# GpSimd makes the low parts of 11 of the last 36 weight tiles

## The edit

The list of tiles whose low part GpSimd makes was empty; it now has 11 tiles. The helpers that read the list are in both kernels: GpSimd's `lo_part` does the same subtraction, VectorE's returns at once for a tile in the list, and each reader waits on the semaphore of the engine that makes the tile.

```diff
-POOL_LO = []
+POOL_LO = [42, 46, 50, 53, 56, 59, 62, 65, 69, 72, 74]
```

## What the kernel has to compute

```python
h = rmsnorm(x, g_pre)
qa, ka, va, fa, za, qb, kb, vb, zb, ga, gb = jnp.split(h @ w_in, cuts, axis=-1)
...
u_a = (o_a.reshape(N, L, A_WIDTH) * jax.nn.silu(za)) @ w_br_a
u_b = (o_b.reshape(N, L, B_OUT_WIDTH) * jax.nn.silu(zb)) @ w_br_b
merged = jax.nn.sigmoid(ga) * u_a + jax.nn.sigmoid(gb) * u_b
x = x + rmsnorm(merged @ w_out, g_post)
x = x + jax.nn.sigmoid(x @ w_ple_gate) * rmsnorm(p_i @ w_ple, g_ple)
```

## Where the time went without the edit

| what | value |
|---|---|
| time, median of 3 runs | 252.9 us (251.87 to 255.47) |
| time of the profiled execution | 253.08 us |
| its span, slowest of 8 cores | 251.2 us (248.9 to 251.2) |
| busy: PE / VectorE / ScalarE / GpSimd | 93% / 66% / 52% / 15% |
| chain that ended last, by engine | PE 57%, VectorE 26%, ScalarE 5%, issue 4%, DMA 4% |
| of it the low parts (VectorE, line 1121) | 13% |
| low parts of whole tiles | 75, 89.2 us in all, 1220 ns each |
| high parts (ScalarE, line 942) | 75, 76.7 us in all, 1051 ns each |

### Its profile

One profiled execution on the slowest core, in us unless ns is written; L12 is line 12 of the kernel. 1 busy time (PEld: TensorE's weight loads), 2 busy tenths in 40 slices (PEclk: granted clock), 3 DMA queues, 4 the chain that ended last, 5 costly groups with the idle time before them and its releaser, 6 DMA issues.

```text
span 251.2 us, 3757 instructions; the slowest of 8 cores (248.9 to 251.2 us)
## 1 busy us (share of the span) xinstructions
PE 232.5 (93%) x1418; PEld 174.3 (69%) x1418; DVE 164.9 (66%) x297; ACT 129.9 (52%) x196; POOL 37.1 (15%) x51
## 2 busy tenths in 40 slices
PE   7699999898999999899999999997979996997994
PEld 6489849846895969596979969964652653553573
DVE  1597897977437523922394768559941699769792
ACT  3777288236227333732470267463916295394841
POOL 2032089000000029294000000000000030000000
PEclk9998999999999999999998999999997998798599
DMA  4997849999914927999999949958580259999101
GB/s 94 287 281 291 254 107 323 178 191 303 290 28 147 254 90 230 252 237 208 155 224 303 318 154 262 310 192 244 175 215 36 86 144 271 357 319 187 17 0 43
DMA packets 17286, 50.60 MB, mean 201 GB/s; under 512 B 4673, under 2 KB 4933, under 8 KB 17124
## 3 DMA queue, kind: packets, MB, share of 16 engines
q1 hardware_dynamic: 14852, 43.12, 59.8%
q0 software_dynamic: 2128, 7.20, 12.3%
q10 hardware_dynamic: 288, 0.04, 0.1%
HBM read 49.38 MB, written 3.32 MB: 210 GB/s over the span
## 4 chain that ended last, share of the span: by engine, by line
PE 57%; DVE 26%; ACT 5%; issue 4%; DMA 4%; SPq 3%; DVEq 0%; ACTq 0%
PE pj L586 41%; DVE w_lo L1121 13%; DMA xT<-in_xT 4%; ACT w_hi L942 3%; SPq L449 2%; PE tr L815 2%; PE tr L923 2%; PE sc L776 1%; PE tr L752 1%; PE sc L775 1%; PE tr L764 1%; PE tr L796 1%; DVE probT L1269 1%; PE tr L599 1%; PE sc L786 1%
## 5 line engine op out<-in xcount | busy, mean ns | idle before, releaser
L1121 DVE TENSOR_TENSOR w_lo<-w_raw,w_hi 128x1024 fp32r<-128x1024 f32 x75 | 89.2, 1220 | 26.2 <-ACT w_hi L942 25.9
L942 ACT ACTIVATE w_hi<-w_raw 128x1024 fp32r<-128x1024 f32 x75 | 76.7, 1051 | 26.2 <-PE pj L586 22.5
L586 PE MATMUL pj<-h_hi,w_hi 128*128 128x258 f32 (+2 forms) x224 | 64.9, 290 | 1.1 <-DVE w_lo L1151 1.1
L586 PE MATMUL pj<-h_hi,w_lo 128*128 128x258 f32 (+2 forms) x224 | 63.6, 284 | 0.0
L586 PE MATMUL pj<-h_lo,w_hi 128*128 128x258 f32 (+2 forms) x224 | 63.4, 283 | 0.0
L586 PEld LDWEIGHTS pj<-h_hi,w_hi 128*128 128x128 f32 x224 | 43.3, 193 | 4.1 <-issue 1.5
L586 PEld LDWEIGHTS pj<-h_lo,w_hi 128*128 128x128 f32 x224 | 43.4, 194 | 0.0
L586 PEld LDWEIGHTS pj<-h_hi,w_lo 128*128 128x128 f32 x224 | 43.3, 193 | 0.0
L586 PE MATMUL pj<-w_hi,h_hi 128*66 128x512 f32 x72 | 28.9, 401 | 1.0 <-DVE w_lo L1121 1.0
L586 PE MATMUL pj<-w_hi,h_lo 128*66 128x512 f32 x72 | 28.4, 395 | 0.0
L586 PE MATMUL pj<-w_lo,h_hi 128*66 128x512 f32 x72 | 28.3, 393 | 0.0
(11 more groups left out here) (298 smaller groups left out, 332.2 us busy)
## 6 DMA issues: line engine op xcount, KB each, us to landing
w_raw<-in_w SPq DMA_DIRECT2D x75, 512.0 KB, 6.7
xT<-in_xT SPq DMA_DIRECT2D x8, 257.0 KB, 7.7
out_buf<-in_buf POOLq DMA_DIRECT2D x6, 256.0 KB, 11.4
out_buf<-in_buf POOLq DMA_DIRECT2D x3, 254.0 KB, 11.5
toep<-gen_dram POOLq DMA_DIRECT2D x4, 176.0 KB, 10.7
w_raw<-in_w SPq DMA_DIRECT2D x2, 256.0 KB, 7.3
kv_buf<-in_buf POOLq DMA_DIRECT2D x2, 256.0 KB, 5.5
x_own<-in_xo POOLq DMA_DIRECT2D x1, 264.0 KB, 5.4
```

Source lines behind the costliest of these rows:

```text
L586: ins = mm(out, lhs[a], rhs[b], start=first and i == 0, stop=last and i == 2)
L942: af(hi_of(n)[:, :], raw(n)[:, :], ACT.Copy).then_inc(S["hi"], 1)
L1121: V.tensor_tensor(lo_of(n)[:, :], raw(n)[:, :], hi_of(n)[:, :].bitcast(F32), ALU.subtract).then_inc(S["lo_v"], 1)
```

## Timing with the edit

Slower: a run takes 1.5% more time than it did.

With 11 low parts on GpSimd the kernel takes 257.35 us (median of 4 runs, 256.54 to 257.71) against the 252.9 us of before. The ratio is 1.0151, with a 95% interval of 1.0099 to 1.0204: slower by 1.5%, about 3.8 us. (The ratio is that of the means, 257.24 over 253.41 us.) Some executions of these kernels, in which pairs of cores were granted a lower clock, took longer; all times and ratios here are of the others, of which the kernel with the 11 subtractions left out has only one. The profiled execution took 257.18 us, its span is 255.4 us on the slowest core (252.7 to 255.4).

A forecast was written before the change was run, and what follows sets the result against it. TensorE was taken as the main limit, also waiting in the last third on a chain through VectorE's low parts. Gains of 2.0, 2.0 and 0.6 us, less 0.3 for loads, gave 252.9 - 4.3 = 248.6 us, range 245.0 to 252.3.

The forecast's parts named there:

- about 13 us of VectorE's time: In the last third: moving 11 low parts of 1.13 to 1.22 us each frees about 13 us, only part counting.
- GpSimd's price: GpSimd's cost per moved low part: 3.0 us for 1024 columns, estimated from four products of 512 columns in 6.07 us.
- What the relief is worth: Gain from low parts leaving the chain: 4.6 us summed over the stretches, less 0.3 for the loads, 4.3 us.
- 2.0 was counted for each: Softmax of mixer B: 2.0 of 2.4 us counted; from 200 to 214 us: 2.0 of TensorE's 2.8 us idle.
- the 0.6 us counted for the output product and ple: From 214 to 232 us: TensorE nearly full, so only 0.6 us of gain counted.
- The way named for a slower kernel: Loads behind tile 59's low part, some 7 us later; late p stops ScalarE: about 258.5 us; over 2% slower, chance 0.06.
- The delay of the low parts: Each moved tile comes some 1.8 us later, but most are wanted several tiles on, so it should be hidden.

## Looking back

### Why the prediction was wrong

The forecast was 248.6 us, faster by 1.7%, within 245.0 to 252.3 us; the kernel took 257.35 us, slower by 1.5%.

**The main cause.** While GpSimd's subtraction runs, VectorE's subtractions and its normalisation of prob do not: the second to start is held until the first is done. A normalisation of 0.59 us took 2.57 us, a low part of 1.22 us up to 3.45 us. With all low parts left on VectorE and the same 11 subtractions only added on GpSimd, for no reader, the kernel went from 253.56 to 270.34 us (ratio 1.0658). With memsets added in their place, which read nothing, it took 254.79 us (1.0062). Six low parts of VectorE in a row took 7.05 us there with two memsets beside them, and 11.33 us with two subtractions. So the loss is not GpSimd's being busy, nor low parts that come late; it is its reading of SBUF beside VectorE's two-operand instructions, and beside the normalisation.

The Trainium skill, in "SBUF — State Buffer", section "Who interferes with whom", says that a VectorE instruction with two SBUF inputs contends with a GpSimd instruction that reads SBUF and not with one that only writes. The runs agree: six low parts took 11.33 us where two added subtractions ran beside them, and 7.05 us where two added memsets did. The section "SBUF: two separate sides" of that page in the Trainium skill says that whichever starts first has the shared ports for the whole instruction. The trace agrees: a normalisation that started 0.34 us after a subtraction of GpSimd ended 0.39 us after it. One row goes beyond that: a subtraction of GpSimd that was on record from 254.04 us, in the kernel with the 11 added, came after four low parts that VectorE started later than that. The section "Who interferes with whom" of the Trainium skill also lists `tensor_scalar`, the normalisation's operation, among those that can contend with GpSimd in a two-port mode; the run with added memsets agrees, 0.89 against 0.59 us.

**The step that failed** was that the change takes about 13 us of VectorE's time, GpSimd being an engine that did nothing but issue four loads there. A free engine was taken for one that does not disturb: what its subtractions do to VectorE was put at nothing, without a reason. The 11 tiles are 11 x 1.22 = 13.4 us; but the 64 low parts that stayed rose from 1220 to 1404 ns, which alone is 64 x 0.184 = 11.8 us, and the two normalisations add 3.9 us. (Of the 11.8 us, 11.1 are six low parts held behind the 11 subtractions; 0.8 us is one held behind the older products at 108 us.) The saving was gone: VectorE's busy time rose from 164.9 to 169.5 us.

**The row that should have warned.** GpSimd's price was worked out from four products of 512 columns in 6.07 us, as a mean of 1.5 us. A row of the kernel before has them apart, shortest, median and longest:

```profile
L552 POOL TENSOR_TENSOR kv_past<-kv_past,q_bc x4: 1277/1294/2312, 107.1 to 111.9; 128x512 f32<-128x512 f32 x4
```

One of the four took 1.0 us longer than the rest, and in that time, at 109.53, VectorE ran one low part of 1.22 us. There VectorE kept its time and GpSimd was held, so VectorE's own rows, 1203 to 1227 ns for all low parts on that core, showed nothing. On two other cores of the same execution the low part started inside one of the four products and was held, for 2.03 and 2.14 us in all; the first, on core 1:

```profile
108.87 2.03 DVE L1121 TENSOR_TENSOR w_lo<-w_raw,w_hi 128x1024 fp32r<-128x1024 f32 x1 [2.90 <-ACT w_hi L942]
```

The estimate of 3.0 us for GpSimd's 1024 columns came out at 2.35 to 3.36.

**What the relief is worth** was sized fairly: 4.3 us after a deduction. With GpSimd only clearing the 11 tiles, whole tiles written and nothing read, the kernel took 249.73 us (0.9849), 3.8 us less than before; with two columns of each cleared, a single execution was 5.4 us faster. So the chain did run through VectorE's low parts, and the reading of it was right. In the trace of the kernel with whole tiles cleared, the low parts that left gave 2.3 us in the softmax of mixer B, of which the stretched normalisations took 1.0 back, and 2.3 us in the branch products (2.0 was counted for each); the 0.6 us counted for the output product and ple did not show. In the changed kernel each tile that left the softmax gave 1.14 us, and the held normalisation right behind it took 1.94 to 1.98 us back. With those two tiles alone on GpSimd the kernel took 255.35 us against 253.40 us (1.0078), about half of the loss.

**The way named for a slower kernel** was another, the loads of the residual rows and of p behind tile 59. They moved from 202.17 to 210.76 us and nobody waited: ScalarE's copy of p followed the instruction before it within 0.3 us. The side was named, the mechanism was not this one; that the 258.5 us named for it lie near the measured 257.35 us is chance, as no row was given for that price. The delay of the low parts was hidden, as forecast: on the slowest core no engine waited for GpSimd's, and on two others TensorE waited 0.4 us at most at a time.

**Left open.** How much of the loss is TensorE's clock was not separated. Between the softmax of mixer B and the sample values the changed kernel lost 1.3 us more; from 175 to 190 us, where TensorE had longer gaps, the profiled core was granted 0.77 against 0.93. But the cores of before had 0.77 to 0.94 there, and two kernels in which GpSimd only writes lost about as much against the same trace of before: 1.1 us with memsets added, 1.4 us with the tiles cleared, which is the faster kernel. So the holding does not explain these 1.3 us; what does is not shown.

### What to carry to other kernels

An idle engine is not a free one: before moving work to GpSimd, look at what VectorE does in the same microseconds, and whether its instructions there have two operands in SBUF while GpSimd reads SBUF too. Here an offloaded subtraction of 2.4 us cost VectorE up to 2.2 us (a low part of 3.45 us for one of 1.22) to save 1.2, and it held a normalisation with one tile operand as well. A few rows of shortest, median and longest times, of both engines where they already overlap, tell this before the change; a mean and an idle share do not.

### What the runs showed of the hardware that was not expected

A held instruction is shown as a long one, not as a wait: a normalisation of 0.59 us stands in the trace as 2.57 us of busy VectorE. Who is held depends on who starts first, and back-to-back VectorE work can keep GpSimd out for long: one of its subtractions, 2.35 us at best, was on record for 8.29 us behind five low parts and one product. VectorE's products with one operand in PSUM ran beside a GpSimd subtraction without loss (two in 0.52 us).
